# Modulation scale by column quarters, a narrower halo projection, and new instruction orders in a hybrid decoder layer

### Which function is being tuned?

```python
mod = silu(c) @ ada_w + ada_b;  shift, scale, gate = split(mod, 3)
h = rmsnorm(x, norm_w) * (1 + scale) + shift           # x: 2048 x 1024, f32
z = h @ w_in     # q latent 256 | kv latent 128 | rotary key 32 | g_att 512 | u 512 | g_pool 512
ckv = rmsnorm(z_kv) ; kr = rope(z_kr) ; q = rmsnorm(z_q) @ w_uq   # 8 heads: 64 nope + 32 rotary
att = causal softmax(q_nope . (ckv w_uk) + rope(q_rope) . kr) @ (ckv w_uv)
pool = (trailing means of u over 2, 4, 8, 16 positions - u) @ w_pool * pool_scale  # 4 groups of 128
x = x + gate * (concat(att * silu(g_att), pool * silu(g_pool)) @ w_out)
y = rmsnorm(x, final_norm_w)
# the sample token does the same against a paged cache of 4096 positions; latents and keys are outputs
```

### What was edited?

- The scale part of the modulation is computed in four column quarters (two loads of 512 KB each) instead of eight row tiles, each quarter turned by two small products against `pick2`, so the key weights of two chunks can be scaled as soon as their quarter is there. The key weights come in two loads. The sample token's square sum moves from the start into the first stretch.
- The halo columns are stored by distance ahead of the own columns in one tensor. Group g of u is projected once, over (2^(g+1) - 1) * 16 halo columns and the 258 own ones: 274, 306, 370 and 498 columns.
- The ga and gp projections move from stage three into stage two; the gate products move from stage two into stage three. Stage two's ring has four banks (3, 0, 1, 4). Some low parts of weights move between VectorE and GpSimd.
- The rotated queries are kept whole and laid into `q_stack` by 12 transfers; the sample's part is picked by 32 small products.
- The final norm's square sums are packed into 4 strips of 66 columns, the square root and the reciprocal run over 66 columns, and the result is spread by a product and read from PSUM.
- Every engine's order up to stage three is a written list.

```diff
-RING = {item: i for i, item in enumerate(x for x in QUERIES + MIDDLE + LAST if x[0] in ON_RING)}
+Q_BANKS, BANKS = (3, 0, 1, 4), (0, 1)
+HALO = (CH - 1) * NB
+TW = HALO + T
...
+PE_ORDER = order("""
+    ada0 ada1 turn0 xs0 x0 xk0 ada2 ada3 xs1 turn1 x1 xk1 ada4 ada5 xs2 x2 xk2 turn2 x3 xk3 xs3 ada6 ada7 xs4 x4 turn3 x5 xk4 xk5 sample0 ada8
...
+    x30 xk28 xk29 xs31 x31 xk30 xk31 q0 key_sums2 q1 spread_key_rms2 s_piece0 spread_rms3 q_sum key_sums3 s_piece1 ga0 spread_key_rms3 s_piece2
+    ga1 nope0 nope1 nope2 nope3 rope0 rope1 s_piece3 ga2 abs0 abs1 abs2 s_piece4 turned0 abs3 abs4 abs5 abs6 abs7 turned1 ga3 picked0 gp0 gp1 vt0
+    vt1 vt2 vt3 gp2 gp3
+""")
...
+MIDDLE = order("""
+    s_new max0 u0 u1 max1 max2 s_score0 s_piece5 u2 s_piece6 max3 max4 max5 gate0 max6 s_piece7 max7 u3 u4 max8 max9 u5 max10 max11 gate1 max12
...
+    max36 s_spread max37 max38 max39 wlow18 mt0 mt1 s_prob0 s_prob1 pooling3 mt2 mt3 s_value mr0 mr1 s_total y0 y1 y2 mr2 mr3 gate_turn y3
+""")
...
+                if a < KC:
+                    first = D + (a // 2) * 256
+                    sp.dma_start(ada[a % ADA_SLOTS][:].rearrange("p (c n) -> p c n", c=GRP), ada_cols[:, GRP * (a % 2):GRP * (a % 2 + 1), first:first + 256]
+                                 ).then_inc(ada_in[a % ADA_SLOTS], 16)
...
+            def turn_scale(q):
+
+                pe.wait_ge(mod_kept, q + 1)
+                pe.wait_ge(strip_ready, 1)
+                if q:
+                    pe.wait_ge(coef_step, q)
+                for h in range(2):
+                    last = pe.matmul(B[2][:, 4 * q + 2 * h:4 * q + 2 * h + 2], mods[q % 2][:, h * P:(h + 1) * P], pick2[:], start=True, stop=True,
+                                     skip_group_check=True)
+                last.then_inc(mod_turned, 1)
...
+        part = qr_lo if to == 1 else qr_hi
+        for i in range(4):
+            rows = q_stack[to * ROPE:(to + 1) * ROPE].rearrange("p j (n i) c -> p (j n) i c", i=4)
+            eng.dma_start(rows[:, :, i, :].bitcast(F32), part[i * ROPE:(i + 1) * ROPE].bitcast(F32)).then_inc(placed, 16)
...
-                    for i in range(4):
-                        rows = slice(i * ROPE, (i + 1) * ROPE)
-                        for g in range(GRP):
-                            dve.tensor_copy(qr_s[g * ROPE:(g + 1) * ROPE, g, 4 * n + i:4 * n + i + 1], bank[rows, OWN:OWN + 1])
-                        last = dve.tensor_tensor(q_stack[ROPE:2 * ROPE, :, 4 * n + i, :], bank[rows, 0:OWN].rearrange("p (j c) -> p j c", j=QJ),
-                                                 qr_hi[rows, n, 0:OWN].bitcast(F32).rearrange("p (j c) -> p j c", j=QJ), ALU.subtract)
+                    dve.tensor_copy(q_col[:, n:n + 1], bank[:, OWN:OWN + 1])
+                    last = dve.tensor_tensor(qr_lo[:, n::2, :], bank[:, 0:OWN].rearrange("p (j c) -> p j c", j=QJ), qr_hi[:, n::2, :].bitcast(F32), ALU.subtract)
...
-                if kind in ("uo", "ga", "gp"):
-                    project(item, f"{kind[0] if kind == 'uo' else kind}{n}", [h_hi, h_lo])
-                if kind == "uh":
+                if kind in ("ga", "gp"):
+                    project(item, f"{kind}{n}", [h_hi, h_lo])
+                if kind == "u":
                     if n == 0:
                         pe.wait_ge(halo_ready, KC)
-                    project(item, f"u{n}", [halo_hi, halo_lo])
+                    g, part = n // U_PARTS, n % U_PARTS
+                    if part == 0:
+                        split_wait(pe, f"u{g}")
+                        ring_bank(("u", n))
+                    bank, at = B[RING[("u", n - part)][1]], slice(HALO - ((2 << g) - 1) * NB, TW)
+                    for c in range(part * KC // U_PARTS, (part + 1) * KC // U_PARTS):
+                        last = mm3(pe, bank[:, 0:TW - at.start], parts(f"u{g}", c), [x[:, c, at] for x in (h_hi, h_lo)], c == 0, c == KC - 1)
+                    if part == U_PARTS - 1:
+                        last.then_inc(ring_done, 1)
...
-                pe.matmul(b_side[:, 0:T], ones[:], y_sq[:, c % 2, :], start=(c == 0), stop=(c == KC - 1), skip_group_check=True).then_inc(y_summed, 1)
+                for g, (_, first, _) in enumerate(Y_STRIPS):
+                    last = pe.matmul(b_side[g * STRIP:(g + 1) * STRIP, 0:YW], ones[:, 0:STRIP], y_sq[:, c % 2, first:first + YW],
+                                     start=(c == 0), stop=(c == KC - 1), skip_group_check=True)
+                last.then_inc(y_summed, 1)
...
-            dve.reciprocal(rstd_y[:], rstd_y[:]).then_inc(rstd_y_ready, 1)
-            dve.wait_ge(rstd_y_ready, 1)
+            dve.reciprocal(y_pack[:], y_pack[:]).then_inc(y_pack_ready, 1)
+            dve.wait_ge(y_spread, 1)
```

More of the change, by code:

```diff
@@ L82 @@
 PIECES = [p for K in range(2) for p in [("t", K, g) for g in (0, 1, 3, 2)] + [("r", K, 0)]]
[L85 to L92, removed]
@@ L95, in middle_schedule, with order @@
[L95 to L115, removed]
-    return items
+def order(text):
+    items = []
+    for word in text.split():
+        kind = word.rstrip("0123456789")
+        items.append((kind, int(word[len(kind):] or 0)))
+    return items
@@ L119, in last_schedule @@
+""")
+SPREADS = [x for x in PE_ORDER if x[0] in ("spread_rms", "spread_key_rms", "spread_own")]
 def last_schedule():
@@ L148 @@
 LAST_ITEM = {name: item for item, name in LAST_USE.items()}
-SPLIT_AFTER = {LAST_ITEM[SPLITS[i - PART_SLOTS]]: i for i in range(PART_SLOTS, len(SPLITS))}
-SPLIT_AFTER[("gate", KC - 1)] = SPLIT_AFTER.pop(LAST_ITEM[SPLITS[SPLITS.index("u0") - PART_SLOTS]])
+SPLIT_AFTER = {LAST_ITEM[SPLITS[i - PART_SLOTS]]: i for i in range(PART_SLOTS, len(SPLITS)) if LAST_ITEM[SPLITS[i - PART_SLOTS]] not in PE_ORDER}
+SPLIT_AFTER = {(k, n + U_PARTS - 1) if k == "u" else (k, n): i for (k, n), i in SPLIT_AFTER.items()}
 class Map:
@@ L628, in _ @@
             step = 0
[L629 removed]
+            for item in MIDDLE:
                 if item in SPLIT_AFTER and SPLITS[SPLIT_AFTER[item]] in POOL_SPLITS:
                     split_low(SPLIT_AFTER[item])
[L632 to L634 removed]
+                if item[0] == "u" and item[1] % U_PARTS == U_PARTS - 1:
+                    g = item[1] // U_PARTS
+                    windows(g, step)
+                    step += g + 2
@@ L645, in _ @@
                     pool.tensor_tensor(dacc[:, j, :, c0:], dacc[:, j, :, c0:], unit_view(p_raw[u % 3], u), ALU.add).then_inc(den_added, 1)
+            pool.wait_ge(valued, NU)
+            for g in range(GRP):
+                last = pool.tensor_copy(spread_y[:, g, :], ident[:, g * STRIP:g * STRIP + 1].broadcast_to([P, P]))
+            last.then_inc(strip_ready, 1)
         @block.scalar
@@ L752, in query_item @@
                     act.wait_ge(ck_ready, XN)
-                    act.activation(qr_hi[:, n, :], bank[:, 0:T], ACT.Copy).then_inc(qr_hi_ready, 1)
-                    for i in range(4):
-                        rows = bank[i * ROPE:(i + 1) * ROPE, 0:OWN].rearrange("p (j c) -> p j c", j=QJ)
-                        for to in (0, 2 * ROPE):
-                            last = act.activation(q_stack[to:to + ROPE, :, 4 * n + i, :], rows, ACT.Copy)
-                    last.then_inc(q_stacked, 1)
+                    act.activation(qr_hi[:, n::2, :], bank[:, 0:OWN].rearrange("p (j c) -> p j c", j=QJ), ACT.Copy).then_inc(q_stacked, 1)
                 if kind == "abs":
@@ L765, in keep_piece @@
                 act.wait_ge(piece_turned, j + 1)
+                if what == "t" and g >= 2:
+                    act.wait_ge(zt_ready, XN)
+                if what == "r":
+                    act.wait_ge(z_spread, XN)
                 if K:
@@ L882, in _ @@
-            act.wait_ge(xs_used, max(e for e in range(KC * XN) if e % X_SLOTS >= 5 or e % HL_SLOTS >= 5) + 1)
-            split_high(0)
-            key_rms(2)
-            own_high()
-            split_high(1)
-            x_rms(3)
-            keep_keys(2)
-            for item in QUERIES:
+            for item in ACT_ORDER:
+                kind, n = item
+                if kind == "wk":
+                    act.wait_ge(wk_in[n >= 2], 16)
+                    act.wait_ge(coef_ready, n // 2 + 1)
+                    act.activation(wk_hi[:, n, :], wk_raw[:, n, 0:KVL], ACT.Copy, scale=coef_a[:, n, 0:1]).then_inc(wk_hi_ready, 1)
+                    act.activation(wkr[:, n, :], wk_raw[:, n, KVL:], ACT.Copy, scale=coef_a[:, n, 0:1]).then_inc(wkr_ready, 1)
+                if kind == "x":
+                    x_high(n // KC, n % KC)
+                if kind == "x_sq":
+                    square(n)
+                if kind == "x_rms":
+                    x_rms(n)
+                if kind == "sample_rms":
+                    act.wait_ge(xs_summed, 1)
+                    act.activation(r_s[:], B[2][:, 300:301], ACT.Sqrt, scale=1.0 / D, bias=eps[:]).then_inc(xs_sd, 1)
+                if kind == "square_keys":
+                    square_keys(n)
+                if kind == "key_rms":
+                    key_rms(n)
```

(125 more changed lines are left out.)

808 lines of the change are left out of this document (397 added, 411 removed).

### What does the profiler show before the change?

How to read it: one execution, slowest core, us unless ns; L and a number is a source line. 1 busy time by engine, 2 the same in 40 slices (tenths; PEclk the granted TensorE clock), 3 DMA queues, 4 the chain that set the end, 5 groups by cost and what they waited for, 6 DMA issues and landing times.

```text
span 398.2 us, 6458 instructions; the slowest of 8 cores (391.3 to 398.2 us)
## 1 busy us (share of the span) xinstructions
PE 321.9 (81%) x2471; PEld 240.2 (60%) x2471; DVE 229.0 (58%) x425; ACT 176.8 (44%) x368; POOL 105.0 (26%) x96
## 2 busy tenths in 40 slices
PE   2639986897798676469999999986999999969990
PEld 0115544664567353348677868873777777759980
DVE  2049427525898782763344478545467767945545
ACT  3046322555585582731122226434666666543430
POOL 2034405122500000220320016100488878800000
PEclk9999995676989896857999999996899999978996
DMA  6998999827582339611101123484000000001503
GB/s 166 305 268 204 277 235 297 280 65 178 182 89 75 109 135 300 172 54 53 54 1 53 54 54 111 124 168 134 0 2 0 0 2 0 2 0 53 160 0 107
DMA packets 41390, 45.04 MB, mean 113 GB/s; under 512 B 5200, under 2 KB 31952, under 8 KB 41104
## 3 DMA queue, kind: packets, MB, share of 16 engines
q1 hardware_dynamic: 40720, 40.71, 37.4%
q0 software_dynamic: 640, 3.93, 3.7%
HBM read 42.20 MB, written 2.43 MB: 112 GB/s over the span
## 4 chain that ended last, share of the span: by engine, by line
PE 51%; DVE 20%; DMA 10%; ACT 9%; issue 7%; POOL 1%; SPq 1%; DVEq 0%; ACTq 0%; POOLq 0%
PE bank L170 9%; PE bank L172 7%; PE bank L171 7%; DMA x_raw<-in_x_t 6%; DVE p_lo L1202 4%; PE bank L1695 3%; DMA ada<-in_ada_w 2%; DVE macc L1135 2%; PE bank L1406 2%; PE bank L1565 2%; DVE x_lo L945 2%; DMA w_raw<-in_ada_w 2%; PE bank L1421 2%; ACT k_stack L715 2%; DVE w_lo L1054 1%
## 5 line engine op out<-in xcount | busy, mean ns | idle before, releaser
L645 POOL TENSOR_TENSOR dacc<-dacc,p_raw 128x512 f32<-128x512 f32 (+2 forms) x36 | 50.3, 1397 | 9.8 <-ACT p_hi L823 6.2
L1202 DVE TENSOR_TENSOR p_lo<-p_raw,p_hi 128x512 fp32r<-128x512 f32 (+2 forms) x40 | 40.1, 1021 | 18.3 <-ACT p_hi L823 17.8
L574 POOL TENSOR_TENSOR x_sq<-x_raw 128x512 f32<-128x512 f32 x20 | 23.9, 1206 | 74.4 <-DMA x_raw<-in_x_t 45.2
L945 DVE TENSOR_TENSOR x_lo<-x_raw,x_hi 128x512 fp32r<-128x512 f32 x32 | 28.1, 886 | 24.2 <-ACT x_hi L654 23.9
L1054 DVE TENSOR_TENSOR w_lo<-w_raw,w_hi 128x1024 fp32r<-128x1024 f32 (+1 forms) x22 | 26.7, 1214 | 20.6 <-ACT w_hi L731 20.6
L170 PE MATMUL bank<-h_hi,w_hi 128*128 128x258 f32 x112 | 33.9, 302 | 1.5 <-DVE w_lo L1054 1.4
L822 ACT ACTIVATE p_raw<-bank 128x512 f32<-128x512 f32 (+2 forms) x40 | 21.8, 546 | 26.0 <-PE bank L1688 25.8
L171 PE MATMUL bank<-h_lo,w_hi 128*128 128x258 f32 x112 | 32.5, 290 | 0.0
L172 PE MATMUL bank<-h_hi,w_lo 128*128 128x258 f32 x112 | 32.4, 289 | 0.0
L1135 DVE TENSOR_TENSOR macc<-macc,bank 128x512 f32<-128x512 f32 (+2 forms) x36 | 22.1, 613 | 17.2 <-PE bank L1567 14.7
L654 ACT ACTIVATE x_hi<-x_raw 128x512 fp32r<-128x512 f32 x32 | 19.9, 623 | 26.9 <-DMA x_raw<-in_x_t 26.6
(11 more groups left out here) (298 smaller groups left out, 837.2 us busy)
## 6 DMA issues: line engine op xcount, KB each, us to landing
ada<-in_ada_w SPq DMA_DIRECT2D x16, 512.0 KB, 8.1
x_raw<-in_x_t SPq DMA_DIRECT2D x32, 256.0 KB, 9.2
w_raw<-in_w_own SPq DMA_DIRECT2D x14, 512.0 KB, 4.1
w_raw<-in_ada_w SPq DMA_DIRECT2D x8, 512.0 KB, 5.2
w_raw<-in_w_out SPq DMA_DIRECT2D x8, 512.0 KB, 5.4
x_own<-in_x_own SPq DMA_DIRECT2D x1, 2048.0 KB, 16.1
out_y<-y_out SPq DMA_DIRECT2D x4, 258.0 KB, 3.1
out_ckv<-ckv POOLq DMA_DIRECT2D x1, 1024.0 KB, 10.0
```

Of the source, the lines that this page charges most:

```text
L574: pool.tensor_tensor(x_sq[e % SQ_SLOTS][:], raw[:], raw[:], ALU.mult).then_inc(x_sq_pool, 1)
L645: pool.tensor_tensor(dacc[:, j, :, c0:], dacc[:, j, :, c0:], unit_view(p_raw[u % 3], u), ALU.add).then_inc(den_added, 1)
L945: dve.tensor_tensor(x_lo[e % HL_SLOTS][:], x_raw[e % X_SLOTS][:], x_hi[e % HL_SLOTS][:].bitcast(F32), ALU.subtract).then_inc(x_lo_ready, 1)
L1202: dve.tensor_tensor(p_lo[n % 3][:, 0:size], p_raw[n % 3][:, 0:size], p_hi[n % 3][:, 0:size].bitcast(F32), ALU.subtract).then_inc(p_lo_read ...
```

### How long did it take before?

| | before |
|---|---|
| median of 3 runs (lowest to highest) | 399.65 us (397.88 to 416.25) |
| the profiled execution's own time | 400.03 us |
| its span, slowest core (all cores) | 398.2 us (391.3 to 398.2) |
| busy: TensorE, its weight loads, VectorE, ScalarE, GpSimd | 321.9, 240.2, 229.0, 176.8, 105.0 us |
| the chain that ended last | PE 51%, DVE 20%, DMA 10%, ACT 9%, issue 7% |

### What happened to the run time?

Change in run time: -7.6%.

The changed kernel takes 368.6 us (median of 4 runs, 366.66 to 369.74); the kernel before took 402.03 us in the same comparison (median of 4). The ratio is 0.9239, with a 95% interval of 0.9161 to 0.9316: faster by 7.6%. The forecast was 370 us, with a range of 354 to 386.

The account below looks back on a forecast made before the run. It took transfers to bound the kernel until about 80 us, chains between engines stage two, and TensorE stage three; savings of 7 + 13 + 6 + 2 + 1.5, about 29 us, gave 370 us, range 354 to 386.

Parts of the forecast that it names:

- The term for ga and gp: Stages three to two: a bit over half of 192 products (23 us) fits idle TensorE time, query transfers counted in; 13 us.
- 7 for the halo: Stage three, u groups: 96 products of 274 to 498 columns replace 192, about 16 us instead of 23; 7 us gone.
- 2 for the order: End of stage three, where maxima are turned: a better order saves 2 us.
- its opposite case: Stages two and three: full 23 us added to two, three kept long; about 396 us; chance within 2% 0.07.
- the forecast's way to the other side: Stage two: query chains wait behind ga and gp, clock falls; about 396 us; chance within 2% 0.07.
- Stage one: Key products start some 10 us earlier, largely held back by transfers; x slots free sooner, own rows ready earlier; 6 us.
- The final norm: Final reciprocal of 1.77 us shrinks to a quarter of its columns, less a spreading product; 1 to 2 us.

### Why was the prediction right, and where its terms were not?

**The main cause.** The kernel went from 402.03 to 368.6 us because stage three, which TensorE fills, went from 95.8 to 64.6 us (from its first maximum to the first exponential), while stage two before it, where TensorE had idle time, stayed at 64.75 and 64.65 us. Two things of like size made that. The ga and gp projections moved from stage three to stage two: with them alone put back, stage three took 93.55 us, stage two 51.95 us and the kernel 381 us, so the move is worth 16 us of a median core's stages and about 13 us of the time. And the rest of the change made stage two 12.8 us shorter, which the two projections filled again (12.7 us).

**The term for ga and gp was too small, and it mixed two things.** The prediction gave 13 us to the move, with the cheaper laying down of the queries counted in. The move alone was worth 16 us of stage time (29.0 less in stage three, 12.7 more in stage two). The rest of the change shortened stage two by a further 12.8 us; of that the queries' transfers are about 6, as the kernel took 375.6 us and stage two 70.5 us with the engines' copies put back. The other 7 us weren't tried apart. The gate products of the modulation, which left the stage, are the nearest candidate: before the change TensorE spent about 6.6 us of stage two on them on core 5 and stood 3.2 us for one of their loads. The four banks and the new order are others. Stages two and three together gave 31 us where the sum had 22 (13 for the move, 7 for the halo, 2 for the order).

**The sum had no term for the gate products, and the 2 us for the order do not show.** The forecast named the gate products only in its opposite case. The 64 gate products take about 4.4 us in the changed kernel's stage three on core 5, an estimate from the starts of the products around them. Without the move of ga and gp stage three fell by only 2.25 us (95.8 to 93.55). That is what 6.8 us for the halo less 4.4 for the gate products leaves, with nothing over for a better order; no run tried the order alone.

**It didn't name what makes the fit possible.** The ring of four banks is no detail. With two banks, and the few swaps in the order that two need, stage two took 24.65 us longer and the kernel about 390 us, more than the 381 us with ga and gp not moved at all. That is close to the forecast's way to the other side, in which the query chains wait behind ga and gp; on core 5 TensorE's waits on evictions of the queries and of ga came to 18.7 us with two banks, and to 0.7 us with four. The granted clock of the stage fell with them, from 1.00 to 0.88 on that core.

**The narrower halo was right in mechanism and size.** 7 us were forecast. With all 498 columns for every group, 13,056 columns more, stage three took 6.1 us longer, 0.47 ns a column; the old form had 514 columns a group, 608 more than now in all for each of 24 products, 6.8 us by that rate. The Trainium skill, in "TensorE: Matmul & The Clock Gate", section "Back-to-back issue gap", gives columns over 2.4 GHz plus 2.5 ns for an isolated gap, by estimate 210 ns for 498 columns, and about 131 ns for 512 columns in a sustained stream. Here products of 498 columns start every 0.225 us, so the first figure is near and the second is not met by these fp32r products.

**Stage one: right in size, wrong in its reason.** The key products started 9.8 us earlier, as the forecast's 10 us had it, and the stage ended 5.35 us earlier where 6 were forecast. But it said that the transfers hold the rest back. With 3.1 MB fewer loaded the stage ended only 2.15 us earlier, not the 10 to 12 us that this would give. One piece of the rest is a wait: two loads of half a kilobyte for the page table, issued at about 2 us before the change and at 28 to 34 us after it, landed at 38 to 44 us, and TensorE stood 1.5 to 7.0 us behind them. With them issued first that wait fell to 0.8 to 1.9 us, stage one ended 2.15 us earlier on the median core, and the kernel's 368.9 us did not differ measurably. In the slowest cores another piece is the load of the last chunk of x, which the new order puts behind loads of weights: on core 0 it took 12 us to land and the stage ended at 117.2 us, 6 us after the median core. Neither 2.15 us is clear of the 3.75 us by which this instant varies between kernels with the same stage one, and no run moved the last chunk's load. So what sets the end of stage one stays open: TensorE is busy for 74 to 81 us of the 92 to 103 after its first 15, at a mean clock of 0.82 to 0.89 (0.85 to 0.93 before), so neither the products nor any one wait fills it.

**The final norm gave almost nothing.** 1 to 2 us were forecast. The reciprocal fell from 1.77 to 0.57 us, but a spreading product of 1.07 us and two more hand-overs came between: 2.31 us before and 2.17 after, from the square root to the first y. The product was named in the forecast, but not its wait.

**The end is set by the slowest core.** The median core gained 38 us in the profiled executions, the slowest 31, but this pair overstates the difference. In seven further executions of the kernel before, the slowest core is 3.6 to 6.4 us above the median core; in the four of the changed one it is 6.1 to 9.5. By the middles of those, 5.05 and 6.85 us, about 2 us of a median core's 35 (394.8 to 360.1 us) were lost to a wider spread. The forecast had no term for it. So 370 us came near the measured time in part by luck: the stages gave 36.5 us where the sum had 29.5, and the wider spread took some of that back.

### What carries over to other kernels?

Look for a stage that one engine fills beside a stage in which it waits for chains, and move independent work of that engine from the first to the second; its worth is read as what leaves the full stage less what the waiting stage grows by, and both must be measured. Give the interleaved work enough buffers that the chain never waits for the filler's eviction: here two banks instead of four cost more than the move was worth. When work moves between stages, give each piece a term in both, the gate products too. Before a change that starts something earlier is priced, look in the trace for the loads, small ones and the last one, that a later place in an order will delay.

### What did the runs show of the hardware that was not expected?

- Denser work raised TensorE's granted clock. In stage two it was 0.79 to 0.86 on the eight cores before, with TensorE busy for about 44 of 65 us; it is 0.94 to 1.00 after, busy for about 53.5 of 65 us. With ga and gp put back alone it was 0.78 to 0.87, busy for about 34 of 52 us. With two banks the same products as after were spread over 85 to 92 us, and it was 0.72 to 0.90. The levels are 1.2 and 2.4 GHz, and the filler made some of the queries' own products quicker: the four that turn the query parts took 0.51 us (median, core 5) with ga and gp put back and 0.38 us after. The 192 products are worth 25.8 us of busy time in stage three and added 19.9 in stage two; the higher clock would explain the 6 us between, an estimate from these two. The forecast had the opposite as its risk.
- The two loads of half a kilobyte that GpSimd issued at 28 to 34 us of the span took 5.0 to 10.0 us to land, with the DMA share at 0.87 (core 5, 28 to 44 us). Issued at 1.4 to 2.2 us they took 4.6 to 6.8 us, and SyncE's 12 transfers of 64 KB that lay down the queries took 2.1 to 2.6 us (medians of the cores), with the share at 0.72 (core 5, 157 to 166 us). The Trainium skill, in "DMA: Bandwidth & Descriptors", section "Anatomy of one DMA — SWDGE (gpsimd) path", gives a fixed part of about 2.0 us for transfers that GpSimd issues; these two took 2.5 to 5 times that. The runs do not separate the other traffic from the issuing engine as the cause.
